# Attention and every gate block moved beside the value projection

## What was changed

The order of the stream: two own chunks behind each chunk of the first key block, three behind the second, four behind 14 of the 16 value chunks, none behind the last two. All 96 chunks of queries, gates and u are then ahead of the end of the values. Attention's units are scored from the eleventh place behind the last key chunk on, one every 3.2 places (4.2 on core 0). The first half of the prompt's values is applied during the second value block, the second half behind the last value, then the new keys' values; only the pooling map's four chunks stand there before the attention projection. The prompt's turned weights are held in SBUF until their values are there, each cache group's result is added to a sum in SBUF, and scores, results and turned weights have one PSUM bank each at a time in place of two for the scores. One group of pages is held instead of two, and the first is gathered early. The window means, the floor and subtraction of the prompt's units and the gating move from GpSimd to VectorE. The ring of the seven cores has 6 buffers through the values instead of 11, 13 from the last value and 25 once attention is done.

```diff
-BESIDE = [2] * (2 * KV_CHUNKS) + [3] * (2 * KV_CHUNKS)
-PAUSED = 44
+BESIDE = [2] * KV_CHUNKS + [3] * KV_CHUNKS + [4] * 14 + [0] * 2
 STREAM = [c for n, chunk in enumerate(KV_STREAM) for c in [chunk] + OWN_STREAM[sum(BESIDE[:n]):sum(BESIDE[:n + 1])]]
-SPREAD = OWN_STREAM[sum(BESIDE):OWN_STREAM.index((OWN_B, B_ATTN, 0))]
-for place in range(PAUSED):
-    due = SPREAD[place * len(SPREAD) // PAUSED:(place + 1) * len(SPREAD) // PAUSED]
-    STREAM += due or [(REST, 0, 0)]
-STREAM += OWN_STREAM[OWN_STREAM.index((OWN_B, B_ATTN, 0)):]
+STREAM += OWN_STREAM[sum(BESIDE):]
...
-GP, HELD = 2, 2
+
+
+GP = 2
 PROMPT, NEW, CACHE = "prompt", "new", "cache"
 GROUPS = NPAGE // GP
-TURN_W, APPLY = 6, 8
-AT_FIRST = KV_LAST[-1] + 2
+
+BIAS, SIZE, SUM, WEIGH, TURN_W, APPLY = 1, 2, 3, 4, 5, 7
+AT_FIRST = KV_LAST[1] + 11
+
+APPLY_HALF = [KV_LAST[2] + 4, KV_LAST[3] + 1]
+APPLY_NEW, TURN_S = KV_LAST[3] + 2, KV_LAST[3] + 3
+GATE_AT = KV_LAST[3] + 3
+
+MERGE_AT = GATE_AT + 2
+POOLED_AT = U_TURN_AFTER[1] + 3
...
-        share = len(prompt) / len(sample)
-        s.AT_ORDER = [u for i, one in enumerate(sample) for u in prompt[ceil(i * share):ceil((i + 1) * share)] + [one]]
+        share = len(prompt) / GROUPS
+        s.AT_ORDER = sample[:1] + [u for i, one in enumerate(sample[1:])
+                                   for u in prompt[ceil(i * share):ceil((i + 1) * share)] + [one]]
         s.AT_UNITS = len(s.AT_ORDER)
         s.AT = {unit: u for u, unit in enumerate(s.AT_ORDER)}
         s.SCORE_AFTER = [AT_FIRST + int(every * u) for u in range(s.AT_UNITS)]
-        s.AT_END = s.SCORE_AFTER[-1] + APPLY + 2
-        assert s.SCORE_AFTER[-1] < FIRST[B_POOL] and s.AT_END <= LAST[B_POOL + 3]
+
+        s.APPLY_CACHE = [min([m + 1 for m in s.SCORE_AFTER if m + 1 >= s.SCORE_AFTER[s.AT[CACHE, g]] + APPLY]
+                             + [s.SCORE_AFTER[s.AT[CACHE, g]] + APPLY + 1]) for g in range(GROUPS)]
+        s.HALF_PARTS = s.P_UNITS // 2
+        s.APPLY_HALF = [max(APPLY_HALF[0], s.SCORE_AFTER[s.AT[PROMPT, s.HALF_PARTS - 1]] + APPLY), APPLY_HALF[1]]
+        assert s.APPLY_CACHE[-1] < KV_LAST[3] and s.APPLY_HALF[0] < KV_LAST[3] and GATE_AT < FIRST[B_ATTN]
+
+        s.AT_FREE = TURN_S + 1
...
-        extra = 2 * s.PARTS if s.HALVES else 0
-        s.SLOTS = s.RAW + extra
-        holds = {slot: -1 for slot in range(s.RAW)} | {slot: KV_LAST[-1] for slot in range(s.RAW, s.SLOTS)}
+        s.AFTER_KV = 2 * s.PARTS + LATE_X if s.HALVES else 0
+        s.AFTER_AT = LATE_PAGES + LATE_KV if s.HALVES else 0
+        s.SLOTS = s.RAW + s.AFTER_KV + s.AFTER_AT
+        holds = {slot: -1 if slot < s.RAW else KV_LAST[-1] if slot < s.RAW + s.AFTER_KV else s.AT_FREE
+                 for slot in range(s.SLOTS)}
...
-ROLES = [Role("few", MANY, FEW, TOKENS, True, 2, 11, 2, 5), Role("many", 0, MANY, P, False, 2.5, 5, 4, 3)]
+ROLES = [Role("few", MANY, FEW, TOKENS, True, 3.2, 1, 6, 2, 5), Role("many", 0, MANY, P, False, 4.2, 1, 5, 4, 3)]
...
-        O_BANK, S_BANK, Z_BANK, W_BANK, OWN_BANK, TURN_BANK = 0, 1, 2, 4, 5, 7
...
+        S_BANK, OWN_BANK, Z_BANK, TURN_BANK, T_BANK = 4, 5, 6, 7, 2
+        KV_COLS = slice(0, 2 * P)
+        Z, W = ps[:, Z_BANK, :], ps[:, TURN_BANK, :]
+        O = ps[:, Z_BANK, :]
+        S, S_NEW = ps[:, Z_BANK, 0:2 * P], ps[:, S_BANK, 0:2 * P]
+        BANK_OF = [i - B_POOL if B_POOL <= i < B_ATTN else
+                   OWN_BANK + (i % 2 if FIRST[i] < KV_LAST[1] or i >= B_ATTN else 0) for i in range(BLOCKS)]
+
+        BANK_BEFORE = [BANK_OF[:i].count(BANK_OF[i]) for i in range(BLOCKS)]
...
                 def score(u):
                     kind, part = s.AT_ORDER[u]
-                    width = s.u_width(u)
-
-                    if u >= 2:
-                        pe.wait_ge(biased, u - 1)
+                    z = Z[0:s.u_rows(u), 0:s.u_width(u)]
+
+                    if u == 0:
+                        pe.wait_ge(n_placed, s.UNITS)
+                        pe.wait_ge(*in_place(max(i for i in range(B_POOL) if BANK_OF[i] == Z_BANK)))
                     else:
-                        pe.wait_ge(kv_kept, s.NB * KV_BLOCKS)
-                    pe.wait_ge(n_placed, s.UNITS)
+                        pe.wait_ge(biased, u)
+                    if applied_by(s.SCORE_AFTER[u]):
+                        pe.wait_ge(s_summed, applied_by(s.SCORE_AFTER[u]))
+                    if s.SCORE_AFTER[u] >= s.APPLY_HALF[0]:
+                        pe.wait_ge(o_kept, 1)
...
+                def apply_half(half):
+
+                    last = s.AT[PROMPT, (half + 1) * s.HALF_PARTS - 1]
+                    pe.wait_ge(w_kept, last + 1)
+                    pe.wait_ge(kv_kept, s.NB * (3 + half))
+                    pe.wait_ge(biased, scores_by(s.APPLY_HALF[half]))
+                    pe.wait_ge(s_summed, applied_by(s.APPLY_HALF[half]))
+                    for here in range(s.HALF_PARTS):
+                        part = half * s.HALF_PARTS + here
...
+                    mm.then_inc(p_applied, 1)
...
+                def apply_cache(u):
+                    part = s.AT_ORDER[u][1]
+                    pe.wait_ge(w_kept, u + 1)
+
+                    pe.wait_ge(biased, scores_by(s.APPLY_CACHE[part]))
+                    if part:
+                        pe.wait_ge(s_summed, part)
+                    if s.APPLY_CACHE[part] > s.APPLY_HALF[0]:
+                        pe.wait_ge(o_kept, 1)
+                    for here in v_page[places(part)]:
...
+                    mm.then_inc(s_applied, 1)
...
+                    if n in s.APPLY_CACHE:
+                        apply_cache(s.AT[CACHE, s.APPLY_CACHE.index(n)])
+                    if n in s.APPLY_HALF:
+                        apply_half(s.APPLY_HALF.index(n))
+                    if n == APPLY_NEW:
+                        apply_new()
...
+                    if 0 <= n - GATE_AT < G_PARTS:
+                        gate(mem.ga, mem.ga_in, n - GATE_AT)
+                    if n == MERGE_AT:
                         for h in range(G_PARTS):
...
+                def scale_gate():
+                    dve.wait_ge(gates_made, 2 * G_PARTS)
+                    dve.wait_ge(psc_in, 16)
+                    for h in range(2):
+                        cols = slice(h * D // 2, (h + 1) * D // 2)
+                        nc.vector.tensor_tensor(mem.gp[:, cols], mem.gp[:, cols], mem.psc[:, cols],
+                                                ALU.mult).then_inc(gate_scaled, 1)
+
+                def gate_pooled(j):
+                    i, cols = B_POOL + j, slice(j * COL, (j + 1) * COL)
+                    dve.wait_ge(gate_scaled, j // 2 + 1)
+                    dve.wait_ge(*in_place(i))
+                    nc.vector.tensor_tensor(mem.mp[:, cols], mem.mp[:, cols], mem.gp[:, cols], ALU.mult).then_inc(pool_gated, 1)
+
+                def merge(j):
+                    i, cols = B_ATTN + j, slice(j * COL, (j + 1) * COL)
+                    dve.wait_ge(*in_place(i))
+                    nc.vector.tensor_tensor(mem.ga[:, cols], kept_at(i), mem.ga[:, cols], ALU.mult).then_inc(attn_gated, 1)
+                    dve.wait_ge(attn_gated, j + 1)
+                    dve.wait_ge(pool_gated, j + 1)
+                    nc.vector.tensor_tensor(mem.mp[:, cols], mem.ga[:, cols], mem.mp[:, cols], ALU.add).then_inc(mixed_made, 1)
...
+                    dve.wait_ge(biased, u + 1)
+                    if u:
+                        dve.wait_ge(decayed, u)
+                    if kind == CACHE:
+                        dve.wait_ge(carried, of_sample)
+                    nc.vector.tensor_scalar(sums, z, 0.0, None, ALU.max).then_inc(floored, 1)
+                    dve.wait_ge(floored, u + 1)
                     dve.wait_ge(soft_made, u + 1)
                     if kind == PROMPT and not s.HALVES:
                         for h in range(4):
...
+                        op = nc.vector.tensor_tensor_scan(sums, sums, soft, mem.carry[:, :] if kind == CACHE else 0.0,
+                                                          ALU.add, ALU.add)
+                    op.then_inc(summed, 1)
+                    dve.wait_ge(summed, u + 1)
                     if kind != PROMPT:
-                        dve.wait_ge(summed, u + 1)
-                        nc.vector.tensor_tensor(z, z, sums, ALU.subtract).then_inc(s_decayed, 1)
+                        nc.vector.tensor_copy(mem.carry[:, :], sums[:, width - 1:width]).then_inc(carried, 1)
+                    nc.vector.tensor_tensor(z, z, sums, ALU.subtract).then_inc(decayed, 1)
...
+                    if n == POOLED_AT:
+                        window_means()
...
+                    if n == MERGE_AT:
+                        scale_gate()
+                        for j in range(4):
+                            gate_pooled(j)
+                    if B_ATTN <= i < B_OUT:
+                        merge(i - B_ATTN)
+                    if B_OUT <= i < B_FF:
+                        add_input(i - B_OUT)
...
+                pool.wait_ge(index_steps, 7)
+                for part in range(s.HELD):
```

(162 more changed lines are left out.)

408 lines of the change are left out of this document (163 added, 245 removed).

## The program it belongs to

```python
h = rms_norm(x, norm1_g) @ w_in                  # 2048 x 8192
q, k, v, u, g_attn, g_pool = split(h)            # 3 x 1024, 1024, 2 x 2048
q, k = rms_norm(q, q_g), rms_norm(k, k_g)        # per head, 16 heads of 64
z = q @ k.T / 8 + sb_bias                        # keys: cache pages and new ones
log_keep = where(causal, log_sigmoid(-z), 0)
a = exp(where(causal, log_sigmoid(z) + cumsum_after(log_keep), -inf))
A = (a @ v) @ w_attn_proj                        # 1024 x 2048
p = window_means(u, (2, 4, 8, 16)) - u           # trailing, 4 groups of 256
B = (p per group @ w_pool) * pool_scale          # 4 x (256 x 512)
x = x + (sigmoid(g_attn) * A + sigmoid(g_pool) * B) @ w_out
gate, up = split(rms_norm(x, norm2_g) @ w_gate_up)   # 2048 x 11264
y = x + (silu(gate) * up) @ w_down               # 5632 x 2048
```

## The kernel as it stood

| what | value |
|---|---|
| median of 3 runs | 927.79 us (925.74 to 955.74) |
| profiled execution: time / span | 928.89 us / 926.7 us (core 7, a "few" core) |
| spans of cores 0 to 7, us | 876.3, 894.7, 913.4, 920.4, 923.9, 925.1, 924.5, 926.7 |
| TensorE matmuls busy | 716.1 us (77%) |
| VectorE, ScalarE, GpSimd busy | 170.5, 183.0, 128.5 us |
| chain that ended last | DMA 53%, TensorE 31%, issue 5%, GpSimd 4% |
| DMA moved | 257.29 MB, of it 17.49 MB on the software queue (the page gathers and small stores) |

### One profiled run, no edit

How to read it: one execution, slowest core, us unless ns; L and a number is a source line. 1 busy time by engine, 2 the same in 40 slices (tenths; PEclk the granted TensorE clock), 3 DMA queues, 4 the chain that set the end, 5 groups by cost and what they waited for, 6 DMA issues and landing times.

```text
span 926.7 us, 8233 instructions; the slowest of 8 cores (876.3 to 926.7 us)
## 1 busy us (share of the span) xinstructions
PE 716.1 (77%) x3295; PEld 277.8 (30%) x3295; DVE 170.5 (18%) x238; ACT 183.0 (20%) x318; POOL 128.5 (14%) x137
## 2 busy tenths in 40 slices
PE   3999999999999855767877766676676776666664
PEld 2566666565555422322211111111111111111110
DVE  4824414311112133421101000000000000000000
ACT  4615214212211334533112000000000000000000
POOL 4720000000004255734410000000000000000000
PEclk9999999999999978976999999999999999999999
DMA  8986667687667897996999999999999999999994
GB/s 237 319 277 176 181 177 193 190 240 209 182 185 226 238 322 237 321 298 190 315 336 325 331 327 318 335 323 334 319 335 322 332 321 337 322 330 328 333 314 171
DMA packets 71055, 257.29 MB, mean 278 GB/s; under 512 B 8233, under 2 KB 8361, under 8 KB 70880
## 3 DMA queue, kind: packets, MB, share of 16 engines
q1 hardware_dynamic: 66000, 239.19, 82.2%
q0 software_dynamic: 5008, 17.49, 6.0%
HBM read 255.52 MB, written 1.17 MB: 277 GB/s over the span
## 4 chain that ended last, share of the span: by engine, by line
DMA 53%; PE 31%; issue 5%; POOL 4%; DVE 3%; ACT 2%; SPq 1%; POOLq 0%; DVEq 0%; ACTq 0%
DMA few_raw<-weights 47%; PE ps L504 17%; PE ps L563 8%; DMA few_kc<-cache_k,few_index_k 4%; PE ps L560 3%; DMA few_x_raw<-xT 2%; PE ps L531 1%; POOL few_vc L1401 1%; POOL few_kc L1401 1%; PE ps L642 1%; DMA few_psc<-pool_scale 1%; DVE few_w_lo L1052 1%; SPq L470 1%; POOL few_z L1419 1%; POOL few_ga L1445 1%
## 5 line engine op out<-in xcount | busy, mean ns | idle before, releaser
L563 PE MATMUL ps<-few_raw,few_h_x 128*64 128x512 f32 x704 | 192.2, 627 | 87.1 <-DMA few_raw<-weights 86.2
L563 PE MATMUL ps<-few_raw,few_act_x 128*64 128x512 f32 x352 | 94.9, 618 | 45.5 <-DMA few_raw<-weights 45.1
L504 PE MATMUL ps<-few_w_hi,few_xb_hi 128*128 128x512 f32 x256 | 106.9, 418 | 15.1 <-DVE few_w_lo L1052 15.0
L563 PEld LDWEIGHTS ps<-few_raw,few_h_x 128*64 128x64 f32 x704 | 35.6, 136 | 235.1 <-DMA few_raw<-weights 233.4
L504 PE MATMUL ps<-few_w_hi,few_xb_lo 128*128 128x512 f32 x256 | 101.8, 398 | 0.0
L504 PE MATMUL ps<-few_w_lo,few_xb_hi 128*128 128x512 f32 x256 | 101.7, 397 | 0.0
L563 PE MATMUL ps<-few_raw,few_xq 128*64 128x512 f32 x320 | 83.5, 632 | 0.0
L1052 DVE TENSOR_TENSOR few_w_lo<-few_raw,few_w_hi 128x1024 fp32r<-128x1024 f32 x32 | 41.4, 1292 | 136.9 <-ACT few_w_hi L753 136.9
L504 PEld LDWEIGHTS ps<-few_w_hi,few_xb_hi 128*128 128x128 f32 x256 | 48.7, 190 | 44.5 <-DVE few_w_lo L1052 19.3
L563 PEld LDWEIGHTS ps<-few_raw,few_act_x 128*64 128x64 f32 x352 | 17.4, 134 | 122.3 <-DMA few_raw<-weights 122.3
L753 ACT CAST few_w_hi<-few_raw 128x1024 fp32r<-128x1024 f32 x32 | 33.4, 1043 | 96.8 <-PE ps L531 92.0
(11 more groups left out here) (155 smaller groups left out, 554.8 us busy)
## 6 DMA issues: line engine op xcount, KB each, us to landing
few_raw<-weights SPq DMA_DIRECT2D x444, 512.0 KB, 18.6
few_x_raw<-xT SPq DMA_DIRECT2D x8, 516.0 KB, 15.0
few_psc<-pool_scale SPq DMA_DIRECT2D x1, 512.0 KB, 5.5
few_x_own<-x_own SPq DMA_DIRECT2D x1, 512.0 KB, 7.4
y<-few_y SPq DMA_DIRECT2D x4, 128.0 KB, 13.7
few_const<-const SPq DMA_DIRECT2D x1, 462.5 KB, 13.4
few_kc<-cache_k,few_index_k POOLq DMA_INDIRECT x16
few_vc<-cache_v,few_index_v POOLq DMA_INDIRECT x16
```

Of the source, the lines that this page charges most:

```text
L504: mm = nc.tensor.matmul(out, x, w[part(n)][:, k, :], start=start and i == 0, stop=stop and i == 2)
L563: mm = nc.tensor.matmul(bank(i)[k * s.ROWS:(k + 1) * s.ROWS, :], operand(i)[:, at, 0:s.ROWS], raw(n)[:, k, :], start=j == 0, stop=kt >= BL ...
```

## Measured

The edit cost 0.87% of the run time.

The changed kernel took 934.18 us (median of 5 runs, 933.04 to 936.49) against 927.79 before: a ratio of 1.0087, 95% interval 1.006 to 1.0115. It is slower by just under 1%. The forecast was 893 us. (Executions in which the cores of one die ran at a lower clock, such as the 955.74 us one of before, count in the medians and ranges but not in the ratios, and no reading rests on them.)

What follows compares the result with a forecast made beforehand. TensorE sets the pace until the values end, the DMA behind it. 314 + 16 + 42 = 372 us, then 496 for loads, 3, 12, 5 and 5 of waits: 893 us, with 8 chances in 10 for 874 to 914.

Steps and rivals of the forecast that it cites:

- the slack: Ahead of the values' end, DMA moves only 215 GB/s; 16 chunks (26 us) and nearly all gathers (about 52 us) fit.
- The sum: Whole kernel: values end near 372 us, then 496, 3, 12, 5 and 5 us are added, giving 893 us.
- the two loads more: Behind the values: two 512 KB loads add 3 us.
- the end: Behind the values: the last chunk's matmul, eviction and store take 12 us.
- the bubble: At the end of the values: second half of the prompt, new keys and pooling map cost perhaps 5 us.
- 16 us for own chunks: Ahead of the values' end: 16 own chunks at 0.98 us each add 16 us of TensorE work.
- 42 for attention's matmuls: Ahead of the values' end: attention's matmuls, 47 us partly at reduced clock, are estimated at 42 us at full clock.
- waits inside the values, some 5: Inside the values: waits cost some 5 us, each unit being spread over five places with a long key/value chunk between.
- The strongest way to the other side: In-order TensorE, one score bank, one held page group, 6 buffers: values wait about 45 us, no gain, about 938 us.

## Looking back

### Why the prediction was wrong

It forecast 893 us (874 to 914) as the gain of moving 16 weight chunks and 17 MB of page gathers from the DMA-bound stage behind the values into the slack of the TensorE-bound stage ahead of them. Measured: 934.18 us against 927.79 before, a ratio of 1.0087.

- **The gain behind the values came.** The sum put that stage at 516 us (496 for the loads, 3, 12 and 5 for the two loads more, the end and the bubble); it took 513.8, against 612.3 before. The DMA moves 322 GB/s there now, 309 before.
- **The work that moves ahead was sized about right.** The sum added 16 us for own chunks and 42 for attention's matmuls at full clock, 58 in all; TensorE's busy time ahead of the end of the values rose by 58.4 us. That it fits so closely is luck: the granted clock beside the values was 0.95, and in the run with the own chunks beside the values not loaded, where it was 0.99, the rise was 54.4.
- **The term that failed is the one for waits: "waits inside the values, some 5".** TensorE's idle time ahead of the end of the values rose by 44.8 us, 34.2 of it beside the values and 10.6 beside the keys. So the values ended at 417.5 us instead of the forecast 377 (372 and these 5), and the 98.5 us gained behind were given back by 103.1 ahead. The profiled spans, 926.7 and 931.3 us, differ by just the 4.6 that are left.
- **The reason given for a small term was wrong.** It was said that each unit of attention is spread over five places with a long key/value chunk between. That spread looks at TensorE's program only. ScalarE and VectorE have programs of their own, which they run in order. In these the split of a key/value chunk into a high and a low part, done five places ahead of the chunk's products, stands before the steps of attention. The change cut the ring of weight buffers from 11 to 6. The split then waits for a load that starts only when the place just behind has been used. Beside the values the loads that ScalarE waited for took 4.2 to 9.7 us, seven of the thirteen longer than the 5.8 us of a key/value chunk's products. ScalarE waited 173.4 us for weights from 25 us to the end of the values, 4.8 before; exponentials, copies, biases and sums of attention waited behind, and TensorE for them.
- **The main cause is shown, not argued.** With the split three places ahead instead of five and nothing else changed, the kernel took 913.21 us instead of 934.18, 0.983 of the kernel before: the same work, and TensorE idle for 35.8 us instead of 61.7 up to the end of the values (16.9 before). ScalarE still waited 104.8 us for weights, so this takes back only 25.9 of the 44.8 us. With the 56 own chunks beside the values not loaded, ScalarE's wait there went to nothing and TensorE's idle time from 34.2 to 7.1 us. With the ring of 6 alone put into the kernel before, ScalarE waited 92.2 us beside the values and TensorE not at all, as no attention was queued behind. It takes both: the late weight and, behind it in the same in-order program, work that TensorE needs.
- **The warned-of way was the one that came, in part by luck.** The strongest way to the other side, waits of about 45 us in the values and 938 us, named the 6 buffers beside the one bank and the one held page group. It did not say that ScalarE and VectorE would stand behind the split. Its 45 us are what takes the whole gain away, not worked out from rows, and of the 44.8 us measured 10.6 lay beside the keys; so the close number is luck. It was given too little chance (0.15 for all times within 2%): the slack was judged from the DMA's mean rate (215 GB/s of 327). Beside the values of the changed kernel the mean was 219 GB/s as well, but while the longest waited-for load was under way the DMA was full (share 0.99, 312 GB/s), and from 275 to 281 us, once TensorE stood and freed no buffers, nearly still (share 0.01).

Smaller points. The page gathers have a share: with only the first group of pages gathered the kernel took 918.15 us, the values ended at 401.1, and TensorE was idle for 18.6 us beside them instead of 34.2. That this is mostly because the weights came earlier is likely (ScalarE waited 65.7 us for them beside the values instead of 86.5), but no run parts it from the waits for pages. The 10.6 us more of idle time in the keys are the ring as well: with the ring of 6 alone the kernel before had 10.7 us more there too. The 7.1 us that stay beside the values when no weight is late are, as far as the times of the steps around them show, waits for steps of attention's own chain on ScalarE and VectorE. Left open is how much a longer ring beside attention's tiles would give, as it was not tried.

### What to carry to other kernels

When a change shortens a ring of buffers, count the lead that a load is left with: ring length less look-ahead, in places, against the time that one load takes among the other traffic. Here a lead of one place was too short and one of three better, and still not enough; other leads were not measured. An engine that prepares a later item in order, ahead of work that is due now, turns a late load into a stall of that work; prepare no earlier than the load can be there. The mean rate of the DMA did not show this, because bursts and still stretches have the same mean as a steady flow. And read the waits of engines that are far from busy: ScalarE was busy for 20% of the span before and after.

### What the runs showed of the hardware

The 512 KB loads that ScalarE waited for beside the values of the changed kernel took 4.2 to 9.7 us from issue to landing. Over the five that took more than 8 us the DMA ran at a share of 0.85 to 0.99 and moved 278 to 349 GB/s, though the mean rate of the stretch was 219 GB/s; all five shared it with other loads, and four of them with page gathers. In the stretch of the kernel before that the DMA filled (450 to 900 us, 327 GB/s) a chunk passes every 1.6 us. The time of one load is thus no matter of the throughput alone.

The gaps also cost clock. TensorE stood until 278.29 for 6.97 us; its granted clock was 0.50 from 275 to 281 us, the 1.2 GHz level, and 1.00, the 2.4 GHz level, from 283 to 285. The 16 matmuls of one application of cached values (L751) took 1.93 us at 342.10, behind a gap of 5.72 us and at a granted clock of 0.50, and 1.00 us at 257.87, at a granted clock of 1.00. Over all the values the granted clock was 0.95 and the matmuls were busy for 192.0 us; with the own chunks not loaded, and 7.1 us idle instead of 34.2, it was 0.99 and the same matmuls were busy for 186.0 us.
